# Stick-breaking head pairs on the two row halves of TensorE, the diagonal mask inside the scan, and the delta rule's pieces in a new order

**Profiler page.** How to read it: one execution, slowest core, us unless ns; L and a number is a source line. 1 busy time by engine, 2 the same in 40 slices (tenths; PEclk the granted TensorE clock), 3 DMA queues, 4 the chain that set the end, 5 groups by cost and what they waited for, 6 DMA issues and landing times. The chain is left out here.

```text
span 1577.0 us, 17298 instructions
## 1 busy us (share of the span) xinstructions
PE 1420.3 (90%) x6050; PEld 759.1 (48%) x6050; DVE 547.6 (35%) x871; ACT 364.8 (23%) x666; POOL 259.1 (16%) x382
## 2 busy tenths in 40 slices
PE   6999999999989999999999687887887887889997
PEld 4456854444457877775555433232232332234443
DVE  3322024325047666664354422112112111124443
ACT  2212132100045555553221110010000010004322
POOL 1000000100024433343110111111111111111110
PEclk9999999999999999999999899899899899999999
DMA  5221044642241121104311599999999999992230
GB/s 192 80 67 67 0 144 125 196 111 92 73 142 41 41 71 43 40 7 201 125 55 54 182 377 421 420 420 421 417 411 401 412 403 400 402 393 97 80 120 40
DMA packets 107930, 306.76 MB, mean 195 GB/s; under 512 B 22625, under 2 KB 61425, under 8 KB 82161
## 3 DMA queue, kind: packets, MB, share of 16 engines
q1 hardware_dynamic: 98096, 289.42, 48.2%
q0 software_dynamic: 9792, 16.80, 2.9%
HBM read 285.16 MB, written 39.90 MB: 206 GB/s over the span
## 5 line engine op out<-in xcount | busy, mean ns | idle before, releaser
L1652 PE MATMUL pe_gu<-w_gu,xT 128*64 128x512 f32 x1024 | 266.2, 680 | 96.6 <-DMA w_gu<-in_w_expert_up 90.9
L251 PE MATMUL ps<-wide,gst 128*128 128x512 f32 x640 | 277.8, 593 | 2.7 <-DVE wide L404 2.7
L1652 PEld LDWEIGHTS pe_gu<-w_gu,xT 128*64 128x64 f32 x1024 | 81.9, 155 | 259.0 <-issue 257.2
L251 PEld LDWEIGHTS ps<-wide,gst 128*128 128x128 f32 x640 | 120.5, 190 | 149.5 <-issue 148.0
L1856 DVE TENSOR_TENSOR hs<-sg,pe_gu 128x256 f32<-128x256 f32 x32 | 13.5, 421 | 360.2 <-ACT sg L1768 360.2
L832 DVE TENSOR_TENSOR_SCAN Pm<-rem,Pm 128x128 f32<-128x128 f32 (+3 forms) x96 | 107.8, 1123 | 76.4 <-ACT brk L766 76.2
L1346 PE MATMUL p_x<-wide,pw 128*128 128x512 f32 x256 | 115.0, 602 | 2.1 <-DVE mx L1206 1.4
L1670 PE MATMUL pe_y<-wide,hTe 128*64 128x512 f32 x512 | 115.5, 592 | 1.1 <-DVE ys L1861 1.1
L928 POOL TENSOR_TENSOR wt<-brk,Pm 128x128 f32<-128x128 f32 (+3 forms) x96 | 88.5, 922 | 164.0 <-DVE Pm L832 161.9
L265 PE MATMUL psk<-w_tok,wide 128*128 128x260 f32 (+1 forms) x384 | 111.7, 453 | 0.0
L1741 PE MATMUL pe_y<-w_gu,xT 128*128 128x512 f32 x256 | 111.2, 592 | 0.0
(11 more groups left out here) (304 smaller groups left out, 1518.2 us busy)
## 6 DMA issues: line engine op xcount, KB each, us to landing
w_gu<-in_w_expert_gate SPq DMA_DIRECT2D x64, 1024.0 KB, 11.9
w_gu<-in_w_expert_up SPq DMA_DIRECT2D x64, 1024.0 KB, 16.7
wide<-in_w_expert_down SPq DMA_DIRECT2D x64, 1024.0 KB, 19.8
gst<-in_w_in SPq DMA_DIRECT2D x20, 512.0 KB, 4.0
wide_tab<-y_d SPq DMA_DIRECT2D x8, 1024.0 KB, 5.7
qkv_d<-y_sb SPq DMA_DIRECT2D x12, 512.0 KB, 2.6
qk_st<-rows_d SPq DMA_DIRECT2D x8, 768.0 KB, 9.9
gst<-qkv_d SPq DMA_DIRECT2D x8, 768.0 KB, 5.4
```

Source lines behind the costliest of these rows:

```text
L251: last = pe.matmul(ps[s][:, c], w_ct[:, s, k, :], hT[:, k, c], start=k == 0, stop=k == KT - 1)
L1652: last = pe.matmul(p_gu[e * CAP:(e + 1) * CAP, :], xT[:, s, k, e * CAP:(e + 1) * CAP], wv[:, e, :, k, :], start=k == 0, stop=k == KT - 1)
```

**Starting point.**

| What | Value |
|---|---|
| Time, median of 3 runs | 1589.88 us (1588.92 to 1589.97) |
| Profiled execution: its own time, its span | 1578.75 us, 1577.0 us |
| TensorE busy, whole span | 1420.3 us (90%) |
| VectorE, ScalarE, GpSimd busy, whole span | 547.6, 364.8, 259.1 us |
| Mean granted clock of TensorE | 0.964 |
| Stretch 620 to 660 us, in the mixers: TensorE, VectorE, ScalarE, GpSimd busy | 39.91, 25.62, 21.53, 14.49 of 40 us |

**Reference program.**

```python
def stick_breaking_attention(q, k, v):            # 8 heads, Dh = 64, blocks of 128 queries
    ...
    for blk in range(seq // SB_BLOCK):
        start, end = blk * SB_BLOCK, (blk + 1) * SB_BLOCK
        logits = jnp.einsum('bhtd,bhsd->bhts', qh[:, :, start:end], kh[:, :, :end])
        causal = jnp.arange(end)[None, :] < (start + jnp.arange(SB_BLOCK))[:, None]
        log_remain = jnp.where(causal, jax.nn.log_sigmoid(-logits), 0.0)
        log_after = lax.cumsum(log_remain, axis=3, reverse=True) - log_remain
        weights = jnp.where(causal, jnp.exp(jax.nn.log_sigmoid(logits) + log_after), 0.0)
        outs.append(jnp.einsum('bhts,bhsd->bhtd', weights, vh[:, :, :end]))

def gated_deltanet(qkv, z, b, a, ...):            # 4 heads, Dh = 128
    ...
    def chunk_step(state, inp):                   # one chunk of tokens after the other
        v_new = u_c - jnp.einsum('bhck,bhkv->bhcv', w_c, state)
        o_c = (jnp.einsum('bhck,bhkv->bhcv', q_c * jnp.exp(gc_c)[..., None], state)
               + jnp.einsum('bhcs,bhsv->bhcv', qk_c, v_new))
        state = (state * jnp.exp(g_last)[..., None]
                 + jnp.einsum('bhck,bhcv->bhkv', k_c * jnp.exp(g_last - gc_c)[..., None], v_new))
        return state, o_c
```

**Change tried.** Two heads of attention now share a pass pair: head 2j lies on rows 0 to 63 of the array and head 2j + 1 on rows 64 to 127, their strips alternate, and one pass holds half of the query blocks of both heads. The logits of a pair of strips are issued back to back into two banks. The mask's matmul is gone: on a strip with the diagonal, the scan adds a tile that is zero but for a one on the diagonal, and starts from zero. The passes are no longer drained one by one, and the loops are unrolled. The delta rule's pieces have fixed places in a table, the transposes of k go to bank GB instead of GA at a later place, the copy of `decay_kk` is dropped, and the scaling of the output by `col_q` is one instruction instead of four.

```diff
-                    sp.dma_start(S["qk_st"][0:SD, i], sqk_d.rearrange("(a h p) t -> p a h t", a=2, p=SD)[:, :, i, :]).then_inc(S["head_in"][i], 16)
+                    sp.dma_start(S["qk_st"][:, i], sqk_d.rearrange("(a g p) t -> p a g t", a=2, p=P)[:, :, i, :]).then_inc(S["head_in"][i], 16)
...
-STRIPS = [(t, c0, min(c0 + 512, (t + 1) * P)) for t in range(NT) for c0 in ((512, 0) if t >= 4 else (0,))]
+ROUNDS = ((0, 2, 6, 7), (1, 3, 4, 5))
+STRIPS = [[(t, n, c0, min(c0 + 512, (t + 1) * P), e) for n, t in enumerate(ts) for c0 in ((512, 0) if t >= 4 else (0,)) for e in range(2)]
+          for ts in ROUNDS]
...
-        OB = pb("OB", [P, NT, SD])
+        OB = pb("OB", [P, 4, P])
...
-        pieces = ["y1", "xq", "z1", "vt_kt", "y2", "z2", "ks", "vn", "ods"]
+        PE_AT = {"y1": 0, "xq": 2, "z1": 5, "vt": 7, "y2": 9, "kt": 11, "z2": 13, "ks": 15, "vn": 18, "ods": 21}
+        ACT_AT = {"y1": 0, "xq": 2, "square": 4, "y2": 9, "vn": 18}
+        DVE_AT = {"scale0": 0, "q": 1, "gain": 1, "x": 2, "v": 3, "sum": 3, "k": 5, "xT": 6, "r": 7, "scale1": 8, "norm": 9, "s": 10, "o": 11}
...
-                    pe.wait_ge(sig_done, i * NS + (k + 1))
-                    diag = c1 == (t + 1) * P
-                    last = pe.matmul(LB[k % 2][:, 0:c1 - c0], qk_st[:, s, 0, t * P:(t + 1) * P], qk_st[:, s, 1, c0:c1],
-                                     start=True, stop=not diag)
-                    if diag:
-                        last = pe.matmul(LB[k % 2][:, c1 - c0 - P:c1 - c0], identb[:], negb[:], start=False, stop=True)
-                    last.then_inc(log_done, 1)
+                    if e == 0:
+                        reach(pe, sig_done, g)
+                    d = slice(e * SD, (e + 1) * SD)
+                    pe.matmul(LB[e][:, 0:c1 - c0], qk_st[d, g2 % 2, 0, t * P:(t + 1) * P], qk_st[d, g2 % 2, 1, c0:c1],
+                              start=True, stop=True).then_inc(log_done, 1)
...
-                    elif piece == "vt_kt":
+                    elif piece == "vt":
                         for h in range(GH):
-                            last = pe.transpose(GC[:, h, :], hd(v, h), ident[:])
+                            last = pe.transpose(GC[:, h, :], v[:, h, :], ident[:])
                         last.then_inc(vt_done, 1)
+                    elif piece == "kt":
                         for h in range(GH):
-                            last = pe.transpose(GA[:, h, :], hd(k, h), ident[:])
+                            last = pe.transpose(GB[:, h, :], k[:, h, :], ident[:])
                         last.then_inc(kt_done, 1)
...
-                            last = pe.matmul(GA[:, h, :], LT[:, h, :], X[:, h, :], start=True, stop=True)
+                            last = pe.matmul(GA[:, h, :], decay_kk[:, i * GH + h, :], X[:, h, :], start=True, stop=True)
...
-                both(body, pe)
+                for g in range(G + 3):
+                    if g < G and g % 2 == 0:
+                        logits(g)
+                        logits(g + 1)
+                    if g < G:
+                        for p in named(PE_AT, 2 * (g % NS)):
+                            delta(p, g // NS)
+                    if 2 <= g < G + 2:
+                        transposes(g - 2)
+                    if g >= 3:
+                        weighted(g - 3)
+                    if g < G:
+                        for p in named(PE_AT, 2 * (g % NS) + 1):
+                            delta(p, g // NS)
...
-                    dve.tensor_tensor_scan(out[:, ::-1], rem[:, k % 2, 0:n][:, ::-1], rem[:, k % 2, 0:n][:, ::-1],
-                                           Pm[:, t % 2, o + c1:o + c1 + 1], ALU.mult, ALU.bypass).then_inc(scan_done, 1)
+                    place = own[:, 512 - m:] if first else rem[:, e, 0:m]
+                    dve.tensor_tensor_scan(Pm[:, e, o + c0:o + c1][:, ::-1], rem[:, e, 0:m][:, ::-1], place[:, ::-1],
+                                           Pm[:, e, o + c1:o + c1 + 1], ALU.mult, ALU.add if first else ALU.bypass).then_inc(scan_done, 1)
...
-                            dve.tensor_scalar(o, GB[:, h, :], c, None, ALU.mult).then_inc(o_step, 1)
+                        dve.tensor_tensor(mx[:, i, 0:GW].rearrange("p (h n) -> p h n", h=GH), GB[:], b3(col_q[:, hs]), ALU.mult).then_inc(o_step, 1)
...
-                    pool.tensor_copy(LT[:], decay_kk[:, ds(i * GH, GH), :]).then_inc(init_ok, 1)
```

More of the change, by code:

```diff
@@ L540, in stage_mixers @@
     z_in, wo_in, nw_in, wo_ok, small_in = S["z_in"], S["wo_in"], S["nw_in"], S["wo_ok"], S["small_in"]
+    v_sb, mx, x_diag = S["v_sb"], S["mx"], S["x_diag"]
+    gst, qk_st = S["gst"], S["qk_st"]
+    chunk_in, head_in, mask_in, dmask_in = S["chunk_in"], S["head_in"], S["mask_in"], S["dmask_in"]
     z_v = S["z_d"].rearrange("(t p) n -> p t n", p=P)
-    v_sb, mx, x_diag = S["v_sb"], S["mx"], S["x_diag"]
     qkv_v = S["qkv_d"].rearrange("(n p) t -> p n t", p=P)
-    sqk_v = S["sqk_d"].rearrange("(a h p) t -> p a h t", a=2, p=SD)
-    assert SH == NT
+    sqk_v = S["sqk_d"].rearrange("(a g p) t -> p a g t", a=2, p=P)
+    assert len(STRIPS[1]) == NS and SH == NT and 2 * SD == P
+    G = NT * NS
+    at = lambda g: STRIPS[g // NS % 2][g % NS]
     with ExitStack() as ctx:
@@ L549, in stage_mixers @@
         sem = lambda n: ctx.enter_context(nc.semaphore(n))
-        LT, X, XT, Y = (sb(n, [P, GH, P]) for n in ("LT", "X", "XT", "Y"))
+        X, XT, Y = (sb(n, [P, GH, P]) for n in ("X", "XT", "Y"))
         QKT, vb, kd, R, VN = (sb(n, [P, GH, P]) for n in ("QKT", "vb", "kd", "Rr", "VN"))
+        St, Sg = sb("St", [P, GH, P]), sb("Sg", [P, GH, P])
         nsq = sb("nsq", [P, GW])
@@ L564, in stage_mixers @@
         wT = sb("wT", [P, 2, 512])
-        negb = sb("negb", [P, P], BF16)
-        identb = sb("identb", [P, P], BF16)
+        own = sb("own", [P, 512])
+        GA, GB, GC = (pb(n, [P, GH, P]) for n in ("GA", "GB", "GC"))
         LB = [pb(f"LB{i}", [P, 512]) for i in range(2)]
         TB = [pb(f"TB{i}", [P, 512]) for i in range(2)]
-        OB = pb("OB", [P, NT, SD])
[L571 to L575, removed]
+        OB = pb("OB", [P, 4, P])
+        setup, own_ok = sem("m_setup"), sem("own_ok")
         qk_done, vt_done, kt_done, xt_done, XT_ok = (sem(n) for n in ("qk_done", "vt_done", "kt_done", "xt_done", "XT_ok"))
-        y_done, z_done, ks_done, vn_done, o_done, ds_done = (sem(n) for n in ("y_done", "z_done", "ks_done", "vn_done", "o_done", "ds_done"))
+        y_done, z_done, ks_done, qs_done, vn_done, o_done, ds_done = (sem(n) for n in ("y_done", "z_done", "ks_done", "qs_done", "vn_done", "o_done", "ds_done"))
         QKT_ok, vb_ok, kd_ok, X_ok, R_ok, Sg_ok, S_ok = (sem(n) for n in (
             "QKT_ok", "vb_ok", "kd_ok", "X_ok", "R_ok", "Sg_ok", "S_ok"))
-        Y_ok, VN_ok, O_ok, init_ok = (sem(n) for n in ("Y_ok", "VN_ok", "O_ok", "init_ok"))
-        o_step = sem("o_step")
+        Y_ok, VN_ok, O_ok, init_ok, o_step = (sem(n) for n in ("Y_ok", "VN_ok", "O_ok", "init_ok", "o_step"))
         nsq_ok, nss_ok, nms_ok, nrs_ok, nz_step, nm_ok = (sem(n) for n in ("nsq_ok", "nss_ok", "nms_ok", "nrs_ok", "nz_step", "nm_ok"))
@@ L587, in stage_mixers, with named, reach @@
             "log_done", "sig_done", "scan_done", "w_done", "wtr_done", "ev_done", "pv_done", "at_done"))
-        STEPS = NS + 3
         LV = 2
-        pieces = ["y1", "xq", "z1", "vt_kt", "y2", "z2", "ks", "vn", "ods"]
[L593 to L600, removed]
+        PE_AT = {"y1": 0, "xq": 2, "z1": 5, "vt": 7, "y2": 9, "kt": 11, "z2": 13, "ks": 15, "vn": 18, "ods": 21}
+        ACT_AT = {"y1": 0, "xq": 2, "square": 4, "y2": 9, "vn": 18}
+        DVE_AT = {"scale0": 0, "q": 1, "gain": 1, "x": 2, "v": 3, "sum": 3, "k": 5, "xT": 6, "r": 7, "scale1": 8, "norm": 9, "s": 10, "o": 11}
+        def named(table, pos):
+            return [name for name, n in table.items() if n == pos]
+        def reach(e, s, n):
+            if n > 0:
+                e.wait_ge(s, n)
         with nc.Block() as block:
@@ L604, in _, with load_z @@
             def _(sp):
[L605 to L612, removed]
+                def load_z(t):
+                    sp.dma_start(z_sb[:, t % 2], z_v[:, t, :]).then_inc(z_in[t % 2], 16)
+                load_z(0)
+                load_z(1)
                 sp.dma_start(nw[:, 0:1], A["gdn_norm_w"][0].rearrange("(p a) -> p a", a=1)).then_inc(nw_in, 16)
@@ L621, in _ @@
                 sp.dma_start(ln_row[:], A["ln_moe"][0:1, :].to_broadcast([P, D])).then_inc(small_in, 16)
[L622 to L630, removed]
+                for i in range(NT - 2):
+                    sp.wait_ge(S_ok, i + 1)
+                    sp.dma_start(gst[:, i % 2], qkv_v[:, :, (i + 2) * P:(i + 3) * P]).then_inc(chunk_in[i % 2], 16)
+                    if i % 2 and i // 2 + 2 < NT // 2:
+                        sp.wait_ge(log_done, (i + 1) * NS)
+                        sp.dma_start(qk_st[:, i // 2 % 2], sqk_v[:, :, i // 2 + 2, :]).then_inc(head_in[i // 2 % 2], 16)
+                    sp.wait_ge(nm_ok, i + 1)
```

(263 more changed lines are left out.)

83 lines of the change are left out of this document (13 added, 70 removed).

**After the run.** Change in run time: -2.8%.

The changed kernel takes 1541.27 us (median of 4 runs, 1538.82 to 1548.61) against 1589.4 us before: a ratio of 0.9716, 95% interval 0.9693 to 0.974, which is 41 to 49 us less. The profiled execution of the kernel after took 1548.61 us with a span of 1546.6 us, that of before 1578.75 and 1577.0. Between these two the difference is smaller, partly because the mixers began at 443.5 us in one and at 451.5 us in the other, behind stages that are the same in both kernels; the granted clock from 10 to 150 us was 0.96 after and 1.00 before. So the mixers are compared by themselves, from the first logits to the end of the last copy out of OB, the bank that gathers the output of attention: 284.5 us before, 243.4 us after, 41.1 less.

The account below looks back on a forecast made before the run. The prediction took TensorE to bound the mixers: 40 us from halved logits and 4.5 from the mask, 44 at most, less 8 of new waits, leave 36, so 1589.9 - 36 = 1554 us, range 1537 to 1582.

Parts of the forecast that it names:

- TensorE sets the pace of the mixers: Mixers, 620 to 660 us: TensorE busy 39.91 of 40 us, so work taken from it should shorten the 35.0 us pass.
- the whole halving, 40 us: Logits on TensorE: about 80 us truly theirs; two heads' logits overlapping on row halves halves that, giving back 40 us.
- a factor that it read from matmuls on half the columns: Matmuls on 64 columns take 0.226 us each against 0.434 on the whole array; about 1.9 expected for rows too.
- halves that do not overlap: Logits of a pair on the row halves: if they do not overlap but no wait is added, about 1583 us.
- The mask was priced at 4.5 us: The mask's matmul behind logits: it delays the next matmul by only 0.07 us; 64 of them give 4.5 us.
- The new waits: Logits of a pair wait for both sigmoids of the pair before: 1 us per pass, 8 us taken off the gain.
- TensorE's other pieces: Rest of the change: k transposes, unrolled loops and fused output scaling move nothing on TensorE.
- The strongest way to a slower kernel: Row halves run one after the other; each of 48 strip pairs makes TensorE wait 0.6 us for sigmoids: 1614 us.

**Why the prediction was right, and where its sum was off.**

The forecast was 1554 us, 36 less than before; 1541 were measured, 45 less by the ratio. The direction and the main cause were right. Three steps were not: the prediction laid the whole saving on logits to overlap, it priced the mask by its own duration alone, and it looked for the new waits in the wrong place.

- That TensorE sets the pace of the mixers held. It was busy for 39.91 of 40 us before and waited for only 2.9 us in a stage of 284.5; after, a pass takes 30.2 us instead of 35.0.
- The main cause is that the logits of two heads run at the same time on the two halves of the rows. Their time on TensorE fell from 81.6 to 41.2 us. With both strips of a pair on the same rows and all else as changed, it was 71.4 us, the kernel took 1560.1 us instead of 1541.3, and the stage was 21.9 us longer, 1.7 of it by a lower clock at its start (0.83 over 10 us). So overlap is worth about 20 of the 41.1 us by which the stage shrank. The Trainium skill's page TensorE: Matmul & The Clock Gate, in Part 3 on packing small matmuls, has a group of matmuls in different row groups last as long as one, plus a few ns for each further one. The trace agrees: a 512-wide pair blocks the engine for 1.06 us, a single strip 1.05.
- The prediction took the whole halving, 40 us, for overlap, by a factor that it read from matmuls on half the columns. (That factor, 1.9, would give 38.) The size, 40.4 us, came out right, but a quarter of it has another source, so the agreement is in part luck. That is part of why halves that do not overlap cost less than forecast: the prediction had about 1583 us for them if no wait is added (1585 by its own terms), and the run had 1560.1. The Trainium skill's page TensorEngine Tiling (Array Packing), under Key Properties, says that a change of the tiling mode drains TensorE. The 0.2 us agree with that, though no run here isolates the drain.
- The mask was priced at 4.5 us, and it had taken 4.5. What the prediction missed is that it also had to go for the halves to meet: put back behind each strip of the diagonal in the changed kernel, it cost 24.8 us, since a matmul on all rows between two halves ends their overlap.
- The new waits were taken off as 8 us. They are 9.7 us against 2.9, so 6.8, and most of them are for the copies out of OB, not, as the prediction had it, for the sigmoids of the pair before; that the size is near is luck. They are why TensorE's extra work costs less than its length: with both strips on the same rows, 30.2 us more of logits cost 21.9 in the stage, as the waits fell from 9.7 to 2.3.
- TensorE's other pieces were to stay as they were. They take 192.6 us instead of 195.5, and about 1.6 of these 2.9 us are clock: the first 6.5 us of the stage before were at a granted clock of 0.52, about 3 us lost in all, and at 1.00 after; three pieces took 1.6 us longer there than in the later passes. No run ties that to the change: three variants with one edit, whose wait ahead of the first logits was 2.5 to 2.9 us, showed 0.83 over 10 us there, and the changed kernel with the same wait of 2.5 us showed 1.00. In what is left two things cancel. The row ahead of each visit to logits is 0.09 us longer than elsewhere, and there are 48 such visits less, which gives about 4 us as an estimate; the pieces grew by about 3 us elsewhere, and the cause of that stays open.
- The sum by the trace is 40.4 + 4.5 + 2.9 - 6.8 = 41.0 us, and the wait ahead of the stage is 1.3 us shorter (2.5 instead of 3.8). The 45 us of the timed runs have 41 to 49 as their interval, so the trace accounts for its lower end. What the rest is stays open; part of it may be the clock outside the mixers, as the mean granted clock of the changed kernel's four runs alone lies between 0.957 and 0.963.
- The place of k's transposes is a small part. Put back behind those of v and into the old bank, they made it 1544.4 us. The other new places were not tested one by one.
- The undrained passes had little to give, as the kernel before hardly waited at their ends. That and the effect of the unrolled loops are read from the traces; no run put back the drain or the loops.

The strongest way to a slower kernel that the prediction named, halves that run one after the other with a wait for the sigmoids at each pair, did not occur. A slower kernel did come, by another way, when the partners were not neighbours: with the second strip one step later it took 1612.0 us, 1.6% above the kernel before. Of the 71.0 us by which its stage is longer than the changed kernel's, some 40 are the lost overlap, some 26 a lower granted clock, and only 2.8 waits.

**What to carry to other kernels.**

Where TensorE is the limit and a contraction has only 64 rows, put two independent ones on the two row halves and issue them with nothing between: not a mask, not a transpose. Here they went into two banks; one bank was not tried. Look for what has to leave the place between them first, and price it by the overlap that it breaks and not by its own duration. When TensorE gets faster, look in the waits for the next releaser in line; here it is ScalarE's copy at the end of a pass.
